# Reordering the head of an eight-core decoder step: two loads, the stores of a factor table, two groups of small vector work, one reduction matmul

## What was changed

Five moves. (1) The scale vector `small1` is loaded ahead of the first token slice. (2) `load_late(1)`, the piece of `u` tile 5, is issued right behind that of tile 4, ahead of the first table inputs and of token rows 4 to 7; it stood behind the factor stores. (3) The eight factor stores leave SyncE's queue and are issued by GpSimd, behind the same semaphore `s_gte`. (4) On VectorE the scaling of D (`DD`) and three of the squarings for the scan (`scan_powers` 0, 1, 2) go ahead of `table(0)` and `table(1)`; the powers stood between the evictions of the turned `u`. (5) The sum of squares of the own tokens (`own_sum`) is made on TensorE behind `u` tile 4 instead of ahead of it, and its root on ScalarE (`norm_root`) behind the squares and the root of token rows 4 to 7.

```diff
--- before.py
+++ after.py
@@ -452,8 +452,8 @@
                     sp.wait_ge(s_ssq, i - 3)
                 sp.dma_start(XT[i % 4][:, :], a["xt"][i]).then_inc(s_xt[i % 4], 16)
 
+            sp.dma_start(SM1[:, :], a["small1"]).then_inc(s_sm1, 16)
             sp.dma_start(XFA[:, 0, 0, :], a["xfa"][0][:, 0, :]).then_inc(s_x0, 16)
-            sp.dma_start(SM1[:, :], a["small1"]).then_inc(s_sm1, 16)
             for k in range(DT - 2):
                 load_piece(k)
             sp.dma_start(SM2[:, :], a["small2"]).then_inc(s_sm2, 16)
@@ -472,14 +472,10 @@
                     sp.dma_start(RAW[NTAB + 4 * jh + c][:, :], a["bt"][c, jh]).then_inc(s_tb[jh], 16)
 
             load_late(0)
+            load_late(1)
             load_b(0)
             for i in range(UA, CH):
                 load_tokens(i)
-            sp.wait_ge(s_gte, 1)
-            for c in range(2):
-                for r in range(NREP):
-                    sp.dma_start(gdr[c, :, r, :, :], GPT[:, c, :]).then_inc(s_gst, 16)
-            load_late(1)
             load_late(2)
             load_b(1)
             load_late(3)
@@ -516,6 +512,10 @@
             pool.wait_ge(s_xs, 1)
             nc.gpsimd.tensor_copy(XS[:, :, 0:1], XO[:, :, N - 1:N]).then_inc(s_xs, 1)
 
+            pool.wait_ge(s_gte, 1)
+            for c in range(2):
+                for r in range(NREP):
+                    pool.dma_start(gdr[c, :, r, :, :], GPT[:, c, :]).then_inc(s_gst, 16)
             pool.wait_ge(s_up, UA)
             nc.gpsimd.memset(U[:, :, NCK:UC], 0.0).then_inc(s_u0, 1)
             pool.wait_ge(s_gst, 128)
@@ -671,10 +671,10 @@
 
             for i in range(UA):
                 u_evict(i)
-            norm_root(None, 0)
             for i in range(4, CH):
                 token_squares(i)
             token_root(1)
+            norm_root(None, 0)
             u_evict(4)
             act.wait_ge(s_smp, 1)
             act.wait_ge(s_xnf, 1)
@@ -976,17 +976,18 @@
                     i.then_inc(s_xnf, 1)
             token_recip(1)
             c_side(1)
-            table(0)
-            table(1)
+
+            def scan_powers(levels):
+                for lv in levels:
+                    cmul(XP[:, lv + 1:lv + 2], XP[:, lv:lv + 1], XP[:, lv:lv + 1], 1)
+
             dve.wait_ge(s_idn, 4)
             link(nc.vector.reduce_sum(E16[:, :], IDN[:, :].rearrange("p (b h) -> p h b", h=HG), axis=mybir.AxisListType.X))
             for q in range(CT):
                 link(ts(DD[:, q, :], E16[:, :], kv(K_DSK + q), None, ALU.mult))
-
-            def scan_powers(levels):
-                for lv in levels:
-                    cmul(XP[:, lv + 1:lv + 2], XP[:, lv:lv + 1], XP[:, lv:lv + 1], 1)
-
+            scan_powers((0, 1, 2))
+            table(0)
+            table(1)
             dve.wait_ge(s_ge, 1)
             tt(GBS[:, :, 0:HG], GBS[:, :, 0:HG], DD[:, :, :], ALU.add).then_inc(s_ge, 1)
 
@@ -1037,10 +1038,9 @@
             for i in range(2):
                 link(nc.vector.memset(VV[i][:, :, :, 0:1], 0.0))
             turn_evict(1)
-            scan_powers((0, 1))
             ext(0)
             turn_evict(3)
-            scan_powers((2, 3))
+            scan_powers((3,))
             turn_evict(5)
             ext(1)
             turn_evict(7)
@@ -1326,9 +1326,9 @@
                 mm(PS[:, 3, 0:P], ONES[:, :], ONES[:, :], start=True, stop=True)
             first_u_tiles()
             pe.wait_ge(s_idn, 4)
+            u_tile(4)
             pe.wait_ge(s_s2, 1)
             own_sum(PS[:, 3, 0:N], SQN, s_own)
-            u_tile(4)
             sample_u()
             u_tile(5)
             sample_sum()
```

## What the kernel has to compute

```python
def hybrid_layer(x, ...):
    xn = rms_norm(x, norm_mix)
    h, gate_b_in, gate_c_in, u, gate_a, gate_s = jnp.split(xn @ w_in, SPLITS, axis=-1)
    conv_y, new_conv_buf = causal_dwconv(gate_c_in * h, conv_buf, conv_a_w, conv_a_b)
    z_a = (gate_b_in * conv_y) @ w_out_a
    ssm_y, new_re, new_im = s5_mimo(u, s_re, s_im, log_dt, lam_re, lam_im,
                                    b_re, b_im, c_re, c_im, d_skip)
    z_b = (gelu(ssm_y) @ w_glu_a) * sigmoid(gelu(ssm_y) @ w_glu_b)
    x = x + (sigmoid(gate_a) * z_a + sigmoid(gate_s) * z_b) @ w_o
    ...  # ConvFFN, per-layer embedding gate

def s5_mimo(u, s0_re, s0_im, log_dt, lam_re, lam_im, b_re, b_im, c_re, c_im, d_skip):
    ...  # abar = exp(lam * dt); bbar = (abar - 1) / lam * b
    bu = einsum('btgh,gph->btgp', ug, bbar)
    s = scan of s[t] = abar * s[t-1] + bu[t]
    y = Re(einsum('btgp,ghp->btgh', s, c)) + d_skip * ug
```

## Baseline

| | before |
|---|---|
| two timed runs | 324.25 and 346.17 us (median 335.21) |
| profiled execution, its own time | 326.66 us |
| its span on the slowest core (core 5) | 324.7 us |
| spans of the eight cores | 319.9 to 324.7 us |
| TensorE busy | 312.3 us (96%) |
| VectorE, ScalarE, GpSimd busy | 171.0, 85.0, 22.3 us |
| share of the chain that ended last: TensorE, DMA, SyncE's queue | 82%, 7%, 7% |
| the largest wait of TensorE before 120 us | 5.1 us, for a late token piece |

### One profiled run, no edit

How to read it: one execution, slowest core, us unless ns; L and a number is a source line. 1 busy time by engine, 2 the same in 40 slices (tenths; PEclk the granted TensorE clock), 3 DMA queues, 4 the chain that set the end, 5 groups by cost and what they waited for, 6 DMA issues and landing times.

```text
span 324.7 us, 6282 instructions; the slowest of 8 cores (319.9 to 324.7 us)
## 1 busy us (share of the span) xinstructions
PE 312.3 (96%) x2553; PEld 273.9 (84%) x2553; DVE 171.0 (53%) x530; ACT 85.0 (26%) x180; POOL 22.3 (7%) x43
## 2 busy tenths in 40 slices
PE   6999949999999999999999999999999999999994
PEld 5444404449999999989999999999999999999994
DVE  2887996697888999302230346445544550000554
ACT  2419640103335000005120432212221230000624
POOL 1000020215500500000000000000000000000000
PEclk9999996999999999999999999999999999999999
DMA  6999969819999999987889888888888988893001
GB/s 160 308 302 338 319 205 247 324 34 355 352 216 169 381 327 343 328 285 246 291 280 306 298 275 279 291 300 304 283 284 302 307 283 300 290 307 135 0 3 65
DMA packets 26636, 84.56 MB, mean 260 GB/s; under 512 B 3424, under 2 KB 5408, under 8 KB 26608
## 3 DMA queue, kind: packets, MB, share of 16 engines
q1 hardware_dynamic: 24864, 80.09, 75.2%
q0 software_dynamic: 1296, 3.55, 4.5%
q10 hardware_dynamic: 448, 0.53, 0.7%
HBM read 82.48 MB, written 1.67 MB: 259 GB/s over the span
## 4 chain that ended last, share of the span: by engine, by line
PE 82%; DMA 7%; SPq 7%; ACT 2%; DVE 1%; issue 1%; ACTq 0%
PE PS L1243 68%; PE PS L1269 7%; DMA XT<-xt 5%; SPq L481 3%; PE PS L1418 2%; DMA XFB<-xfb 2%; SPq L445 2%; SPq L444 1%; PE PS L1295 1%; ACT XNF L579 1%; PE PS L1467 1%; PE PS L1464 1%; PE PS L1319 1%; SPq L453 1%; PE PS L1528 0%
## 5 line engine op out<-in xcount | busy, mean ns | idle before, releaser
L1243 PE MATMUL PS<-XNF,RAW 128*128 128x131 f32 (+2 forms) x1280 | 147.7, 276 | 0.0
L1243 PEld LDWEIGHTS PS<-XNF,RAW 128*128 128x128 f32 x1280 | 145.2, 190 | 1.9 <-issue 1.6
L1243 PE MATMUL PS<-GU,RAW 128*128 128x129 f32 x352 | 39.5, 275 | 0.0
L1243 PEld LDWEIGHTS PS<-GU,RAW 128*128 128x128 f32 x352 | 39.4, 192 | 0.0
L1269 PE MATMUL PS<-RAW,XFB 128*128 128x512 f32 x64 | 30.5, 636 | 5.1 <-DMA XFB<-xfb 5.1
L1269 PEld LDWEIGHTS PS<-RAW,XFB 128*128 128x128 f32 x64 | 12.9, 205 | 21.5 <-issue 15.5
L1261 PE MATMUL PS<-RAW,XFA 128*128 128x512 f32 x64 | 27.9, 594 | 1.6 <-ACT RAW L579 1.6
L1144 DVE TENSOR_TENSOR XO<-PS,XO 128x262 f32<-128x262 f32 (+1 forms) x8 | 3.4, 428 | 45.1 <-PE PS L1243 44.9
L1261 PEld LDWEIGHTS PS<-RAW,XFA 128*128 128x128 f32 x64 | 12.0, 190 | 16.2 <-issue 14.1
L1172 DVE TENSOR_TENSOR AE<-PS,RS 128x1 f32<-128x1 f32 x22 | 3.5, 158 | 32.7 <-PE PS L1243 32.6
L579 ACT ACTIVATE CFV<-AE,SM 128x131 f32<-128x131 f32 x22 | 10.9, 496 | 36.2 <-DVE AE L1173 36.0
(11 more groups left out here) (235 smaller groups left out, 310.5 us busy)
## 6 DMA issues: line engine op xcount, KB each, us to landing
RAW<-w SPq DMA_DIRECT2D x124, 512.0 KB, 5.6
XT<-xt SPq DMA_DIRECT2D x8, 512.0 KB, 11.2
XFB<-xfb SPq DMA_DIRECT2D x4, 512.0 KB, 11.9
RAW<-bt SPq DMA_DIRECT2D x4, 512.0 KB, 15.4
RAW<-gdr POOLq DMA_DIRECT2D x4, 512.0 KB, 14.2
RAW<-w SPq DMA_DIRECT2D x7, 256.0 KB, 7.3
XFA<-xfa SPq DMA_DIRECT2D x7, 256.0 KB, 7.3
XO<-xown SPq DMA_DIRECT2D x1, 532.0 KB, 10.7
```

Of the source, the lines that this page charges most:

```text
L1243: return mm(o, RAW[h % NR][:, w], x, start=first, stop=last, **chk)
```

## Forecast, written ahead of the run

TensorE was taken as the bound of the first 80 us: 7.6 us saved, less about 4 us of waiting, leaves 3.5 to 4, less up to 2.5 for clock; 2 to 3 off 324.25 gives 322 us, range 317.5 to 326.5.

## Timing with the edit

The kernel now needs 0.99% more time.

| | before | after |
|---|---|---|
| median of the timed runs | 324.64 us (10 runs) | 327.61 us (11 runs) |
| ratio to the kernel before, 95% interval | | 1.0099 [1.0069, 1.0129] |
| profiled execution, its own time | 326.66 us | 327.65 us |
| span of the slowest core | 324.7 us (core 5) | 325.8 us (core 7) |
| median span of the eight cores | 322.1 us | 322.7 us |

The change made the kernel 1.0% slower, about 3 us. The ratio leaves out two slow runs of before, of 346.17 and 378.02 us, which lie 7% and 17% above its fastest. The two profiled executions differ by 1.0 us only, since that of before lay 2 us above its own median; so the traces say where time moved, and the timed runs how much in all.

What follows compares the result with a forecast made beforehand.

Steps and rivals of the forecast that it cites:

- Tile 5 without its wait: At `u` tile 5 on TensorE: its 5.1 us wait and 2.5 us of lower clock both go, 7.6 us.
- The 0.4 us hoped for at the start, from the scale vector: At TensorE's start: loading the scale vector first perhaps gains 0.4 us.
- VectorE reaches the first table later: On VectorE ahead of table(0): reciprocal moves from 42.99 to about 46.5 us; table(0) starts near 63, ends near 70.5 us.
- The wait for the weights of half 6: At TensorE's projections: half 6 lands near 76.5 us, TensorE wants it at 72.7, so it waits about 4 us.
- Behind this stage VectorE keeps up: On VectorE among the evictions, behind the table stage: 3.8 us less to do, so it keeps up.
- The stores on GpSimd's queue: At token rows 4 to 7: they come 2 to 3 us later behind 512 KB more and beside the stores.
- The way to the other side: Token rows sharing DMA with GpSimd's stores come 6 us later, table(0) ends near 74 us, standstill outweighs gain: 327 us.

## Afterwards

### Why the prediction was wrong

The forecast was a gain of 2 to 3 us (322 us); measured was a loss of 3 us (324.64 to 327.61 us, ratio 1.0099).

**The main cause.** The moved loads and stores delay the last token row, the root of the own norm was put behind that row, and 5.3 us of D scaling and scan powers were put ahead of the tables. All three lie in one chain on VectorE that frees the weight slots and makes the first eviction of the turned `u` (the copy that frees a PSUM bank for the next turns of `u`). In the median of the eight cores the last row is squared 3.1 us later (45.5 against 42.4 us), the first table starts 4.0 us later (63.6 against 59.6), the first eviction 2.5 us later (79.1 against 76.6). TensorE ended its `u` tiles 1.9 us earlier (67.2 against 69.0 us, medians) and then stood still for 3.2 instead of 0.7 us between 72 and 104 us, waiting for weights and for that eviction; its first product with the input table began at 85.7 instead of 85.3 us, so the 1.9 us were gone. The proof is in the undoing: with the VectorE moves alone undone the kernel took 0.9977 of the time before, with the root's move alone undone 0.9965, with both undone 0.9916, with the stores alone put back into SyncE's queue behind the token rows 0.9964; and with the two compute moves alone, in the old order of loads, 0.9978. So the compute moves cost nothing in the old order of loads. In the new one, which by itself gains 0.8%, the root's move costs about 0.6%, VectorE's move about 0.5%, and both together about 1.8%, more than their sum, since they use up the same slack (the 4.0 to 5.8 us for which VectorE of before waited for the gathered factors of the first table).

**Tile 5 without its wait: right in mechanism, too large in size.** The forecast took 5.1 us of wait and 2.5 us of clock from the slowest core. In the kernel after tile 5 waits for nothing and takes 7.13 us. But on the eight cores of before the wait was between 0 and 5.1 us, 2.9 in the median, and only four of them ran tile 5 at a lower granted clock (0.50 for 3 to 7 us). On four cores that started early part of the gain went into a wait of 0.9 to 1.8 us for the sample row's eviction, which hangs on the same late root. So 7.6 us was the best case of one core; 1.9 us arrived behind the `u` tiles. The 0.4 us hoped for at the start, from the scale vector, did not show: the first `u` tile starts at 6.5 us in the median of both kernels, at the latest at 10.2 instead of 8.0 us. With the scale vector alone moved back the loss stayed, at 0.7% (95% interval 0.3 to 1.0%).

**VectorE reaches the first table later: right in the median, not on the cores that count.** Forecast were the reciprocal near 46.5 us and the first table near 63 us; the medians were 47.2 and 63.6 us, but 50.6 and 66.9 us on the slowest core. (The D scaling ahead of it took 1.5 us, where the forecast had read 1.8 us.) In the changed kernel the last row was squared between 44.0 and 48.8 us on the eight cores, in the one before between 41.5 and 42.7 us. The three cores with the latest rows (46.5, 48.6 and 48.8 us) had spans of 325.2 to 325.8 us, the other five 320.3 to 323.1 us. The time is that of the slowest core, and the changed kernel's slowest core stands further from the rest: over its twelve executions the median core took 323.1 us and the slowest 325.8 us, over 24 executions of the kernel before 321.7 and 323.2 us (medians). So about half of the loss lies in all cores and half in this spread; with the stores put back the two were 320.8 and 322.1 us. What spreads the cores was not isolated.

**The wait for the weights of half 6 (the first weight load that the first table holds back), of about 4 us, with another fall of the clock: smaller, and the clock fell elsewhere.** The wait was 0.6 to 1.8 us on the seven cores where it occurred (1.19 us on the slowest), because TensorE came later than forecast (77.1 instead of 72.7 us on the slowest core). The granted clock stayed at 1.00 from 72 to 84 us on the slowest core. It fell to 0.50 on two other cores, near 80 us, behind waits of 2.95 and 2.28 us for the eviction.

**"Behind this stage VectorE keeps up": the step that failed.** The forecast counted the 3.8 us of powers that left the evictions, but not that the first eviction itself stands behind both tables on VectorE. It had no slack to lose: before, VectorE came to it at 77.88 us with 1.01 us of idle time on one core, and the trace shows no idle time ahead of it on the others. VectorE set the pace here already: on five of the eight cores of before TensorE stood still for 0.2 to 1.7 us ahead of its first product with the input table, and began it 0.1 us after VectorE's last eviction. On core 1 of before, which ends that eviction at 83.63 us (the profile names no releaser and writes "issue"):

```profile
82.95 0.68 DVE L996 COPY U<-PS 128x512 f32<-128x512 f32 x1
```

```profile
83.73 1.98 PE L1418 MATMUL PS<-U,W1T 128*64 128x129 f32 x32 [1.66 <-issue]
```

The part that was counted came true: without three of the powers among them, the four evictions took 4.8 us from the first one's start to the last one's end on six cores and 6.5 us on two, against 8.3 to 8.7 us before. But the first one came 2.5 us later to a TensorE that was 1.9 us earlier, and TensorE waited for it on all eight cores, 0.9 to 3.0 us. No term of the sum had a price for that.

**The weight stream: a second missing term.** The slots of eight halves wait for the input tables, and the loads behind them wait in the same queue. The second table ended at 82.1 us on the slowest core of after, against 75.1 us on that of before. The load that stands six places behind the last of these eight was issued at 87.1 us and landed at 115.5 us, against 80.6 and 106.9 us before, so TensorE stood again near 115 us. Its time to landing hardly changed (28.4 against 26.3 us); its issue did. Five of the eight cores had such waits (0.2 to 2.2 us in all). With both compute moves undone none had one.

**The stores on GpSimd's queue** were forecast to share the DMA engines with the token rows, and did. On the slowest core the last row was issued at 34.9 us and landed at 48.8 us; the eight stores were issued behind it, from 35.4 us on, and landed ahead of it, by 47.3 us. The Trainium skill says under "DMA: Bandwidth & Descriptors", section "Issuing engines are not separate DMA queues", that transfers of different engines interleave on the same 16 DMA engines whichever engine started them. The trace agrees: the stores of GpSimd's queue overtook the row that SyncE's queue had issued before them. From issue to landing the last row took 9.6 us in the kernel before, 13.1 us in the changed one, and 11.5 us with the stores put back into SyncE's queue behind the rows (medians). How much of the 1.6 us between the last two is due to the stores themselves stays open, as putting them back also held the late piece of tile 6 back by 9.6 us. With the stores put back the last row was still 1.8 us later than before (44.2 against 42.4 us, medians); the piece of tile 5 that stands ahead of it is the likely reason, which no run isolated.

**The way to the other side.** The forecast's strongest rival was that the rows come 6 us later, the first table ends near 74 us, and the time is 327 us. The slowest core shows the first two (48.8 against 42.5 us on the slowest core of before, and 74.4 us), and the time was 327.61 us. What it had otherwise is the standstill: the longest wait there was for the eviction and not for weights (2.32 against 1.19 us), without a fall of the clock.

### What to carry to other kernels

When a wait is to be filled with moved work, add up all the moves that want to fill it: here a late root, D scaling and powers, and a delayed token row met in slack of 4.0 to 5.8 us, the wait for the gathered factors. With any one of the three taken back in whole or in part the kernel was no slower than before (ratios 0.9964 to 0.9978), and together they overran the slack. Price a move in the new order and not in the old: the compute moves were free in the old order of loads and cost 1.8% in the new one. Follow an engine's queue past the consumer that you look at, to the next operation that another engine waits for; here it was an eviction behind two tables. And take waits from all cores, since the slowest core's large wait may be an outlier that most of the others do not have.

### What the runs showed of the hardware that was not expected

Eight stores of 64 KB took 9.14 us to issue from SyncE's queue on the slowest core of before (10.34 us in the kernel that put them back), but 4.90 us from GpSimd's. The difference lies mostly in two stores: on SyncE's queue the fifth and sixth took 2.65 and 2.12 us to issue, the other six 0.60 to 0.77 us; on GpSimd's each took 0.59 to 0.78 us. What held up the two was not isolated.
